# Top-k masks transposed by DMA, an opening with fewer and finer transfers, and a re-planned order of units in a decoder layer on Trainium2

## The diff under test

1. The masks of tiles 2 to 15 go from `junk` to `maskT` by one transposing DMA each, 14 in all, on the SyncE queue; the 133 TensorE transposes and 22 copies out of PSUM are gone. Whoever used the mask, or rewrites `junk`, waits on `mk_in`.
2. The eight constants are packed on the host into one 128x448 f32 array, loaded by one transfer.
3. `blank` (zeros) feeds 34 matmuls of 128x512 (`warm`) ahead of the first real one; their result is not used.
4. Projections `qi`, `q`, `k` and gates wait for the pieces of `x` one by one between their matmuls, and not for all four first (`ki` and `v` still wait for all). The query weights are loaded as separate units `lqi`, `lq`, in the same order as before.
5. The durations in `parts_of` and the priorities of `Plan` are others (`LEAD`, `NUDGE` by job, `SWITCH_US`), so units run in another sequence; the assignment of PSUM banks and of evictions follows from it.

```diff
+WARM = 34
@@ all_units
-    units = [("const",), ("load", "w_kw"), ("xl", 0), ("load", "w_qi"), ("load", "w_q"), ("xl", 1), ("xl", 2), ("xl", 3)]
+    units = [("const",), ("warm",), ("xl", 0), ("load", "w_kw")] + [("lqi", j) for j in range(4)] + [("lq", j) for j in range(4)]
+    units += [("load", "w_k"), ("load", "w_v"), ("xl", 1), ("xl", 2), ("xl", 3)]
@@ parts_of: durations and order only
 def mm(n):
-    return n / 2400 + 0.005
+    return n / 2400 + 0.0026
...
-        m, nb = i // 4, min(8, i + 1 - j0)
-        part("pe", nb * 0.06, [("dve", ("mask", i))] + free, take=[u])
-        part("any", evict_us(128 * nb, 2), [("pe", u)] + free, frees=[u])
+        part("sp", 0.6, [("dve", ("mask", i))] + free, lag=2.5, mb=0.033 * (i + 1))
@@ Plan
-LEAD = {"sc": 40, "ixa": 150, "rl": 150, "ixb": 150, "ga": 300, "gb": 300, "q": -600, "k": -600, ...
+LEAD = {'bis': -1336, 'cb': -1296, 'cc': -971, 'const': 311, 'cu': 65, 'cw': -2259, 'dn': -1004, ...
+SWITCH_US = 0.12
+NUDGE = {('at', 0, 0): 6040, ('at', 0, 1): 3430, ... ('ix', 1): 6074, ... ('qp', 0): 1976, ...
-                rank[x.engine, u] = n - (10000 if u[0] in URGENT else LEAD.get(u[0], 0))
+                rank[x.engine, u] = n - (10000 if u[0] in URGENT else LEAD.get(u[0], 0) + NUDGE.get(job_of(u), 0))
-                    us += 0.1
+                    us += SWITCH_US
@@ TensorE program
-    def project(group, p, w, x, n=NCH):
+    def project(group, p, w, x, n=NCH, pieces=()):
         for c in range(n):
+            if pieces and c % 2 == 0:
+                pe.wait_ge(*pieces[c // 2].at("in"))
             i = nc.tensor.matmul(p, w(c), x[:, c, :], start=(c == 0), stop=(c == n - 1))
+        if kind == "warm":
+            pe.wait_ge(*dve.at(("blank",)))
+            for n in range(WARM):
+                nc.tensor.matmul(k.ps.psum[:, 3584:4096], k.blank[:, 0:128], k.blank, start=True, stop=True)
-        elif kind == "mk":
-            _, i_, j0 = u
-            nb = min(8, i_ + 1 - j0)
-            b = bank(u)
-            pe.wait_ge(*dve.at(("mask", i_)))
-            for j in range(nb):
-                i = nc.tensor.transpose(b.bf16[:, j * 128:(j + 1) * 128], k.junk[i_ % 2][:, (j0 + j) * 128:(j0 + j + 1) * 128], k.ident)
@@ ScalarE and VectorE programs: the "mk" copies are removed; waits on "mk" become waits on mk_in, for example
-                    act.wait_ge(*pe.all([("mk", i_ - 2, j0) for j0 in range(0, i_ - 1, 8)]))
+                    act.wait_ge(*k.mk_in[0].at(("in", i_ - 2)))
@@ SyncE program
-            for dst, src in ((k.ident, k.ident_d), (k.ident2, k.ident2_d), ... (k.convw, k.convw_d)):
-                nc.sync.dma_start(out=dst, in_=src).then_inc(*k.const_in.on("all", 16))
+            nc.sync.dma_start(out=k.consts, in_=k.consts_d).then_inc(*k.const_in.on("all", 16))
+        elif kind == "mk":
+            i_ = u[1]
+            m, off = i_ // 4, i_ % 4 * 128
+            sp.wait_ge(*dve.at(("mask", i_)))
+            if m > 1:
+                sp.wait_ge(*dve.all(at_all("sc", [m - 2])))
+            nc.sync.dma_start_transpose(out=k.maskT[m % 2][:, 0:i_ + 1, off:off + 128], in_=k.junk[i_ % 2][:, 0:128 * (i_ + 1)]).then_inc(*k.mk_in[i_ % 2].on(("in", i_), 16))
```

More of the change, by code:

```diff
@@ L164, in proj_all @@
 def proj_all():
-    return [(kind, j, 3) for kind in ("qi", "q") for j in range(4)] + [("ki", 3), ("kit", 3), ("k", 3), ("v", 3)]
+    return [(kind, j, m) for kind in ("qi", "q") for j in range(4) for m in range(4)] + [(kind, m) for kind in ("ki", "kit", "k", "v") for m in range(4)]
 PRE = [(name, i) for name, ns in (("w_o", range(4)), ("w_dn", range(6, 16)), ("w_up", range(16))) for i in ns]
@@ L205, in wdn_after @@
     if q < 3:
-        return [("mk", i, j0) for i in (14, 15) for j0 in (0, 8)]
+        return [("ixb", 7, 3, 3)]
     if q < 6:
@@ L253, in bisect_units @@
     for i in (2 * p, 2 * p + 1):
-        units += [("mask", i)] + [("mk", i, j0) for j0 in range(0, i + 1, 8)]
+        units += [("mask", i), ("mk", i)]
     return units
@@ L368, in parts_of @@
     if kind == "const":
-        part("sp", 3.5, lag=6.0)
-        part("dve", 4.0)
+        part("sp", 1.6, lag=3.0, mb=0.12)
+        part("dve", 1.9)
+    elif kind == "warm":
+        part("pe", 2.0 + WARM * 0.24)
     elif kind == "xl":
-        part("pool", 2.2 if u[1] == 0 else 0.9, lag=2.0, mb=1.0)
+        part("pool", 4.5 if u[1] == 0 else 2.1, lag=3.0, mb=1.2)
     elif u == ("load", "w_kw"):
-        part("pool", 0.6, lag=2.0, mb=0.15)
-    elif u == ("load", "w_qi"):
-        part("pool", 2.2, lag=2.0, mb=1.0)
+        part("pool", 0.8, lag=2.0, mb=0.18)
+    elif kind in ("lqi", "lq") or u in (("load", "w_k"), ("load", "w_v")):
+        part("pool", 0.55, lag=2.0, mb=0.3)
     elif kind == "ki":
@@ L393, in parts_of @@
             free = all_on("pe", at_all("sc", [0]))
-        part("pe", 8 * mm(512), [("pool", ("xl", m)), ("pool", ("load", "w_qi" if kind == "qi" else "w_q"))] + free, take=[u])
+        weights = ("load", "w_" + kind) if kind in ("k", "v") else ("l" + kind, u[1])
+        part("pe", 8 * mm(512), [("pool", ("xl", m)), ("pool", weights)] + free, take=[u])
         after = [("pe", u)] + free
@@ L398, in parts_of @@
         part("any", (0.8, 1.0) if kind == "v" else evict_us(512), after, frees=[u])
-    elif u == ("load", "w_q"):
-        part("pool", 3.2, lag=2.0, mb=1.5)
     elif kind == "dw":
@@ L431, in parts_of @@
         if it == 0 and i >= 4:
-            after += [("pe", ("mk", i - 2, j0)) for j0 in range(0, i - 1, 8)]
+            after.append(("sp", ("mk", i - 2)))
         part("dve" if i % 2 else "act", 0.15 + n / 960 if i % 2 else 0.30 + n / 1200, after)
@@ L437, in parts_of @@
     elif kind == "mk":
-        _, i, j0 = u
-        m, nb = i // 4, min(8, i + 1 - j0)
+        i = u[1]
+        m = i // 4
         free = all_on("dve", at_all("sc", [m - 2])) if m > 1 else []
-        part("pe", nb * 0.06, [("dve", ("mask", i))] + free, take=[u])
-        part("any", evict_us(128 * nb, 2), [("pe", u)] + free, frees=[u])
+        part("sp", 0.6, [("dve", ("mask", i))] + free, lag=2.5, mb=0.033 * (i + 1))
     elif kind == "sc":
@@ L446, in parts_of @@
         after = [("any", ("q", hp, m)), ("any", ("k", j // 4)), ("pe", pv_before(m, hp, j))]
-        masked = [("any", ("mk", i, j0)) for i in range(max(2, 4 * m), 4 * m + 4) for j0 in range(0, i + 1, 8)]
+        masked = [("sp", ("mk", i)) for i in range(max(2, 4 * m), 4 * m + 4)]
         part("dve", 0.12 + n / 960, [("act", u), ("dve", ("const",))] + masked)
@@ L537, in parts_of @@
         if q < 3:
-            part("pool", 0.6, all_on("pe", wdn_after(q)) + all_on("dve", masks_all()), lag=2.0, mb=1.36)
+            part("pool", 0.6, all_on("pe", wdn_after(q)) + all_on("dve", masks_all()) + all_on("sp", [("mk", 14), ("mk", 15)]), lag=2.0, mb=1.36)
         else:
@@ L555, in parts_of @@
         tt = 4 * g + t
-        part("dve", 4.1, [("pe", u), ("sp", ("hr", tt)), ("dve", ("l3", tt - 2)), ("sp", ("load", "lnp2"))] + ([("sp", ("l3", tt - 3))] if tt > 2 else [("sp", ("lh", x)) for x in range(NT - 3, NT)] + [("act", ("nb", x)) for x in range(NT - 3, NT)]), frees=[u + (0,), u + (1,)])
+        part("dve", 4.1, [("pe", u), ("sp", ("hr", tt)), ("dve", ("l3", tt - 2)), ("act", ("ln", NT - 2)), ("act", ("ln", NT - 1)), ("sp", ("load", "lnp2"))] + ([("sp", ("l3", tt - 3))] if tt > 2 else [("sp", ("lh", x)) for x in range(NT - 3, NT)] + [("act", ("nb", x)) for x in range(NT - 3, NT)]), frees=[u + (0,), u + (1,)])
     elif kind == "l2":
@@ L570 @@
 AFTER_PAIRS = (("attention", (1,)), ("gates", ()), ("convolution", ()))
-LEAD = {"sc": 40, "ixa": 150, "rl": 150, "ixb": 150, "ga": 300, "gb": 300, "q": -600, "k": -600, "v": -600, "qi": -300, "ki": 5, "kn": 5, "kit": 5, "pp": -20, "wo": -40, "lh": 10, "ln": 10, "nb": 10, "hT": 10, "pre": -5, "gw": 40, "up": -5}
+LEAD = {'bis': -1336, 'cb': -1296, 'cc': -971, 'const': 311, 'cu': 65, 'cw': -2259, 'dn': -1004, 'down': 1078, 'dw': 1116, 'ga': 878, 'gb': -1115, 'gl': 2324, 'gs': 3830, 'gw': 519, 'hT': 503, 'hr': 981, 'ixa': 330, 'ixb': -301, 'ixe': 1924, 'k': -1034, 'ki': 811, 'kit': 1773, 'kn': 341, 'l2': -731, 'l3': 1033, 'lh': -769, 'ln': 702, 'lq': -4, 'lqi': -6, 'mask': -437, 'mk': 1341, 'nb': -524, 'pp': -1, 'pre': 4376, 'pv': -671, 'q': 403, 'qi': 1182, 'range': -2782, 'rl': 406, 'sc': -108, 'up': -9, 'v': 170, 'warm': 2148, 'wdn': -361, 'wo': -50, 'wup': -1183, 'xr': -890, 'ym': -2000}
 SAME_SHAPE = 0
+SWITCH_US = 0.12
```

(92 more changed lines are left out.)

## The program it belongs to

```python
# x (8, 2048, 1024) f32; one layer
z = x @ w_in                                   # split into the parts named below
y_a = b_gate * causal_depthwise_conv3(c_gate * u)
# indexer: 8 heads of 64, causal
score = sum_h wi[t,h] * relu(qi[t,h] . LN(ki[s])) / sqrt(64 * 8)
sel = top 256 keys of score for each query t   # s <= t
y_b = softmax(q . k[sel] / 8) @ v[sel]         # 8 heads, 2 kv heads, head dim 64
m = sigmoid(gate_A) * (y_a @ P_a) + sigmoid(gate_B) * (y_b @ P_b)
h = LayerNorm(alpha * x + m @ W_o)
out = LayerNorm(alpha * h + square(relu(h @ W_up)) @ W_down)
```

## Where the time went without the edit

| | before |
|---|---|
| device time, median of 3 runs | 1119.04 us (1118.42 to 1216.69) |
| the profiled execution, span of its slowest core | 1120.6 us (cores 1104.3 to 1120.6) |
| TensorE busy | 1055.5 us, 94% |
| VectorE / ScalarE / GpSimd busy | 669.0 / 508.0 / 333.4 us |
| mean granted TensorE clock, slowest core | 0.985 |
| HBM traffic | 147.32 MB read, 49.28 MB written |

### Profiler output for the unedited kernel

One profiled execution on the slowest core, in us unless ns is written; L12 is line 12 of the kernel. 1 busy time (PEld: TensorE's weight loads), 2 busy tenths in 40 slices (PEclk: granted clock), 3 DMA queues, 4 the chain that ended last, 5 costly groups with the idle time before them and its releaser, 6 DMA issues.

```text
span 1120.6 us, 20722 instructions; the slowest of 8 cores (1104.3 to 1120.6 us)
## 1 busy us (share of the span) xinstructions
PE 1055.5 (94%) x6773; PEld 465.0 (41%) x6773; DVE 669.0 (60%) x1203; ACT 508.0 (45%) x707; POOL 333.4 (30%) x793
## 2 busy tenths in 40 slices
PE   4899989999989699999888999999999999999997
PEld 2344434434334233344334444444444444444443
DVE  1468678897868888878648867534323422442144
ACT  1478778888968956776303344400330032003200
POOL 6276365543411540001338744201001100110011
PEclk9899999999999899999998999999999999999999
DMA  9841166764563159945697776922541254125010
GB/s 132 127 77 21 20 112 151 171 134 133 145 157 58 20 98 149 144 82 146 216 318 253 248 265 210 314 81 76 166 167 44 76 186 153 42 89 170 1 57 38
DMA packets 35480, 146.94 MB, mean 131 GB/s; under 512 B 5200, under 2 KB 5456, under 8 KB 29264
## 3 DMA queue, kind: packets, MB, share of 16 engines
q1 hardware_dynamic: 28080, 110.34, 29.3%
q0 software_dynamic: 7296, 35.28, 21.2%
HBM read 147.32 MB, written 49.28 MB: 175 GB/s over the span
## 4 chain that ended last, share of the span: by engine, by line
PE 81%; DMA 6%; issue 4%; POOL 3%; DVE 3%; ACT 2%; SPq 0%; DVEq 0%; POOLq 0%; ACTq 0%
PE psum L855 42%; PE psum L1023 20%; PE psum L961 5%; PE psum L997 4%; PE psum L945 3%; DMA sgr<-g_scr 3%; PE psum L908 3%; DMA xT<-x_t 2%; PE psum L925 2%; ACT ptile L1098 1%; DVE sgr L1395 1%; POOL tk L1504 1%; DMA w_gs<-w_g 1%; PE psum L1006 1%; DVE st L1177 1%
## 5 line engine op out<-in xcount | busy, mean ns | idle before, releaser
L855 PE MATMUL psum<-mT,wup 128*128 128x512 bf16 x1024 | 223.6, 379 | 0.4 <-ACT rt L1149 0.4
L1023 PE MATMUL psum<-w_dn,upT 128*128 128x512 bf16 x1024 | 221.7, 379 | 0.0
L1149 ACT ACTIVATE rt<-psum 128x512 bf16<-128x512 f32 x128 | 76.4, 597 | 303.3 <-PE psum L855 299.0
L1098 ACT ACTIVATE ptile<-psum 128x1024 bf16<-128x1024 f32 (+3 forms) x160 | 135.8, 895 | 61.4 <-PE psum L945 61.2
L1023 PEld LDWEIGHTS psum<-w_dn,upT 128*128 128x128 bf16 x1024 | 100.2, 98 | 120.8
L855 PEld LDWEIGHTS psum<-mT,wup 128*128 128x128 bf16 x1024 | 99.9, 98 | 119.4 <-issue 0.5
L1459 POOL TENSOR_SCALAR mv<-mv 128x1 f32<-128x1 f32 (+1 forms) x36 | 15.0, 417 | 415.8 <-DVE mv L1165 395.8
L1422 DVE TENSOR_TENSOR upT<-rt 128x512 bf16<-128x512 bf16 x128 | 58.0, 456 | 132.7 <-ACT rt L1149 131.1
L1173 DVE SCALAR_TENSOR_TENSOR xr<-xr,psum 128x512 f32<-128x512 f32 x64 | 43.6, 682 | 131.9 <-PE psum L1023 129.3
L855 PE MATMUL psum<-xT,w_gs 128*128 128x512 bf16 x512 | 120.7, 380 | 1.3 <-DMA w_gs<-w_g 1.1
L1301 DVE TENSOR_SCALAR_CACHE_REDUCE junk<-score,tk 128x512 bf16<-128x512 f32 (+6 forms) x70 | 107.8, 1540 | 17.8 <-POOL tk L1500 11.3
(11 more groups left out here) (114 smaller groups left out, 1291.4 us busy)
## 6 DMA issues: line engine op xcount, KB each, us to landing
wup<-w_up_b SPq DMA_DIRECT2D x32, 1024.0 KB, 6.1
g_scr<-sgs SPq DMA_DIRECT2D x32, 512.0 KB, 4.5
sgr<-g_scr SPq DMA_DIRECT2D x32, 512.0 KB, 6.6
w_up_b<-w_up POOLq DMA_DIRECT2D x16, 512.0 KB, 10.6
xr<-x SPq DMA_DIRECT2D x16, 512.0 KB, 5.0
h_scr<-nn SPq DMA_DIRECT2D x16, 512.0 KB, 5.5
xr<-h_scr SPq DMA_DIRECT2D x16, 512.0 KB, 4.3
out<-nn SPq DMA_DIRECT2D x32, 256.0 KB, 3.7
```

The lines of the kernel that those rows point to most:

```text
L855: i = nc.tensor.matmul(p, w(c), x[:, c, :], start=(c == 0), stop=(c == n - 1))
L1023: i = nc.tensor.matmul(b.f32, k.upT[f][:, t * 128:(t + 1) * 128], k.w_dn[f // 4][:, f % 4, half * 512:(half + 1) * 512], start=(f == 0), s ...
L1098: nc.scalar.activation(out=k.ptile[:, a % RING, :, 0:n], in_=ps.both(u + (0,), n), func=AF.Exp, scale=0.125).then_inc(*done.on(("exp", m, ...
L1149: nc.scalar.activation(out=k.rt[n % 3], in_=ps.of(u).f32, func=AF.Relu).then_inc(*done.on(u))
```

## On the chip

Faster: a run takes 1.8% less time than it did.

| | before | after |
|---|---|---|
| device time, median of 14 runs each | 1118.28 us | 1099.5 us |
| ratio (95% interval) | 1 | 0.9822 (0.9802 to 0.9842) |
| profiled execution, its slowest core (all cores) | 1120.6 us (1104.3 to 1120.6) | 1104.0 us (1083.6 to 1104.0) |
| median core of that execution | 1111.7 us | 1091.1 us |
| mean granted clock, slowest core | 0.985 | 0.987 |

The ratio is a gain of 1.8%, 20 us of 1118.28; it leaves out the runs in which one die ran slow, which the medians include.

What follows compares the result with a forecast made beforehand. TensorE was taken to bound the kernel, busy for 1055.5 of 1120.6 us; gains of 10 + 1 + 4 + 3 + 10 = 28 us gave 1091 us, with a range of 1072 to 1112 us.

Steps and rivals of the forecast that it cites:

- faster by over 2%: Outcome for the whole kernel's time, given a chance of 0.64; within 2% was given 0.29.
- Transposes off TensorE: 133 mask transposes on the bounding TensorE, 9.4 us busy and 1.5 us idle before them, counted as about 10 us gained.
- strongest way to the other side: Transposing transfers land late behind saturated queues; `junk` and the attention wait; 14 delays of 3 us cost 42 us, giving 1133 us.
- slower by over 2%: Outcome for the whole kernel's time, given a chance of 0.07.
- The opening: Start of the kernel, where TensorE waits for x: 1 us from constants, 4 from the second block, 3 from the warm-up.
- constants 1: TensorE's 15.7 us wait for the first block of x mostly stays; the one constant transfer may bring 1 us.
- second block of x 4: TensorE's 4.4 us wait for the second block can be filled by early projections of the first block: 4 us.
- warm-up 3: First matmuls at the lower clock after idling, and 30 to 50 us at 0.83: warm-up should return about 3 us.
- The new sequence: Remaining TensorE waits outside the opening, about 37 us; a fourth to a third counted as gained, 10 us.

## Review

### Why the prediction was partly right: the total held, its split did not

The change took the kernel from 1118.28 to 1099.5 us, a ratio of 0.9822 (0.9802 to 0.9842), 20 us of gain by the ratio; 28 us, to 1091 us, were forecast, in a range of 1072 to 1112 us. Direction and range held; the size was 8 us too large, and faster by over 2% was given the best chance where it became 1.8%.

**The main cause.** Moving the masks' transposes to DMA paid because the sequence was planned anew with it. On the sequence of before, the mask transfers alone made the kernel 19 us slower (ratio 1.0169, 1.0140 to 1.0197). On the sequence of after, taking them away again cost 11.5 us (0.9925 against 0.9822). The 20 us of gain are these 11.5 us and 8.4 us from sequence and opening. The link, by the traces, is the buffer `junk`: the next tile pair's first count overwrites it, and has to wait for the transfer. Those waits of ScalarE and VectorE were 26.7 to 31.0 us on each core on the old sequence and 0.9 to 4.7 us on the new one, which runs relus and other tiles' work between the mask and that count; TensorE, behind them, waited 22 us more on the old sequence than it had before the change. The rule "Overlap DMA with compute" of the Trainium skill ("DMA: Bandwidth & Descriptors", section "Rules for kernel authors") says to issue early, compute, and wait late; these two runs show both sides of it.

**Transposes off TensorE, 10 us.** The size was right, on the new sequence alone: 11.5 us, give or take 3, for transposes and copies. TensorE's part was priced at 8.6 us by adding 133 transposes whose results nobody reads; in the kernel before they were busy for 9.4 us. What failed was the step that took the term as independent of the order of work. The prediction's strongest way to the other side, 14 late landings of some 3 us each that hold up `junk` and the attention, was in the main what happened on the old order, through `junk` and not through the attention: TensorE idled 22 us more there, and the kernel was 19 us slower. The prediction gave slower by over 2% a chance of 0.07 with the new sequence in the change, and there it did not happen.

**The opening, 8 us (constants 1, second block of x 4, warm-up 3).** On the median core the first real product began at 14.5 us and not 15.5, the 1 us forecast, though no run shows that the constants did it. The wait of 2.4 to 5.5 us for the second block, 4.4 on the core that the prediction read, went on all eight cores: TensorE was busy for 18.9 to 19.4 of the 20 us from 30 to 50, where it was 14.1 to 17.6. The warm-up was mis-sized: without it the fourth block's first product came 0.5 us later on the median core (76.3 against 75.7 us), and the kernel's time, 0.9855 (0.9827 to 0.9883), can't be told from 0.9822. On five of eight cores TensorE idled again for 2.9 to 4.6 us behind the warm-up, and the granted clock in 10 to 20 us was 0.83. The prediction also counted the clock of 0.83 in 30 to 50 us among what the warm-up would mend; that clock stood behind the wait for x and went with it, with the warm-up or without.

**The new sequence, 10 us from the other waits.** Opening and sequence together were put at 18 us; with the masks back on TensorE they measure 8.4 us. This is the mis-sized term, and its 9.6 us are more than the whole excess of 8 us. How the 8.4 us divide between the two was not measured apart; on the old sequence with mask transfers the opening brought nothing in the end (1.0251 with it, 1.0169 without). Of TensorE's waits outside the opening, on the median core those for the exponentials went from 10.0 to 6.1 us, and to 6.4 with the masks back on TensorE, so the transfers are not what shortened them; those for VectorE's merge products stayed, 7.6 and 7.2 us.

**The slowest core.** In the profiled execution a mask's transfer took 55.2 us on one core and left TensorE idle for 8.8 us, and at the lower clock just after; the core ended at 1104.0 us where the median core was at 1091.1. This was one core of eight. In eight of the ten runs that the ratio rests on, the slowest core ended between 1091.6 and 1099.3 us, and in the other two at 1104.0 and 1106.6, so the accident, if that is what the two are, is not in most of them. What it takes from the gain was not shown: with the loads next to that transfer held back, the ratio was 0.9802 (0.9779 to 0.9825), not to be told from 0.9822. On the median core, averaged over the same runs, the transfers gained 15 us (1104.6 us with the masks back on TensorE, 1089.4 without), more than the 11.5 of the slowest.

### What to carry to other kernels

A unit moved from a computing engine to a transfer keeps its source buffer busy for longer. Look first at who overwrites that buffer, and how much other work stands in that engine's queue between the producer and the overwriting; without it the same change cost 19 us here, and with it gained 11.5. Price such a change on the order it will run in, since the rows of the old order give the engine's saving but not the new wait, and hold all else in place when you test a part. A warm-up has to reach to the first real work on every core, so read its end and that start on all of them. And compare medians over cores: on the slowest cores alone the warm-up looked three times as large as it was.

### What the runs showed of the hardware

A transposing transfer was slow beside plain ones. On a core without the accident, the mask of tile 11 (384 KB: 12 blocks of 32 KB) and a plain store of 512 KB, issued one after the other in 252.5 to 262 us; the columns are KB where known, and us from issue to landing:

```profile
g_scr<-sgs SPq DMA_DIRECT2D x1, 512.0 KB, 5.3
maskT<-junk SPq DMA_TRANSPOSE x1, 10.1
```

The quickest mask landed in 2.4 us; the longest landing on each core was 14.2 to 55.2 us, while the 32 plain stores of 512 KB on the first core took 2.6 to 10.8 us, 5.2 in the median. The packets under 512 B rose from 5200 to 21664 for the whole kernel. Their issue held SyncE's queue for 1.2 to 8.8 us each on the slowest core, a plain one usually 0.32. The Trainium skill ("Advanced Engine Details and Errata", section "X-Bar Transpose (TRN2)") states that "TRN2 transpose DMAs are as fast as regular DMAs"; by the two rows above this case shows 38 KB/us against 97, both from issue to landing and with loads of another queue under way, so here the measurement decides.

The second surprise is the spread: the longest of the same 14 transfers of the same program took 14 to 55 us on eight cores in one execution.

The third is the clock behind a warm-up. TensorE ran 34 matmuls in a row, then idled until its first data came: on the three cores where that was 1.8 to 2.7 us the granted clock in 10 to 20 us was 1.00, and on the five where it was 2.9 to 4.6 us it was 0.83.
